# Expert outputs added to the result rows inside the expert loop

## What was changed

The attention rows are stored in the outputs while `merge_and_route` runs. Routing also works out, for each place of each block, its gate and its row in the two outputs; unused places get a row number beyond the end, which the indirect transfers skip. The gate is multiplied in where the two halves of the hidden layer are multiplied. In the loop GpSimd gathers the output rows of an expert's tokens (one indirect transfer for the sample output, then one for the prompt output), VectorE adds the expert's output from PSUM to them, and GpSimd scatters the sums back (two more transfers). The gather of one expert waits until the scatter of the expert before has landed. The store of the blocks, `combine`, and the zero fill are gone. The gather of the first rows and the first load of `w_down` move into the routing block.

```diff
-        zeros = k.cat[:, KD, W:D]
...
-                pool.memset(zeros, 0.0).then_inc(s_zero, 1)
-                pool.wait_ge(s_zero, 1)
-                pool.wait_ge(s_acc, 2)
-                spare = k.ys[EXPERTS * BLOCK:(EXPERTS + SPARE) * BLOCK].rearrange("(p b) (j n) -> p (b j) n", p=P, n=W)
-                pool.dma_start(spare, zeros.unsqueeze(1).to_broadcast([P, SPARE * (D // W), W])).then_inc(s_spare, 16)
...
+                    sp.wait_ge(s_h, i + 1)
+                    to = io["y_sample"].rearrange("b t d -> (b t) d") if ORDER[i] == 0 else k.y_rows[P * (ORDER[i] - 1):P * ORDER[i]]
+                    sp.dma_start(to, k.h[0:rows_of(i), ORDER[i], :]).then_inc(s_start, 16)
...
-                    dve.tensor_tensor(whose[:, j], routing(k, "blocks").unsqueeze(1).to_broadcast([P, T, E + SPARE]),
-                                      block_of[:, j].unsqueeze(2).to_broadcast([P, T, E + SPARE]), ALU.is_equal).then_inc(q_whose, 1)
-
-                chain.link(dve.scalar_tensor_tensor(out=slot_f[:], in0=block_of[:], scalar=float(BLOCK), in1=shift[:], op0=ALU.mult, op1=ALU.add))
-                dve.tensor_copy(k.slots[:], slot_f[:])
+                    choosing.tt(whose[:, j], routing(k, "blocks").unsqueeze(1).to_broadcast([P, T, B]),
+                                block_of[:, j].unsqueeze(2).to_broadcast([P, T, B]), ALU.is_equal)
+                    dve.tensor_tensor(token_of[:, j], whose[:, j].bitcast(F32), routing(k, "token1").unsqueeze(2).to_broadcast([P, T, B]),
+                                      ALU.mult).then_inc(q_whose, 1)
...
-                dve.tensor_copy(k.order[:], k.ps[:, SUM, 0:E + SPARE])
+                found = k.ps[:, SUM, 0:B]
+                dve.tensor_scalar(beyond[:, 0], found, 0.5, float(BEYOND), ALU.is_lt, ALU.mult)
+                chain.link(dve.tensor_scalar(beyond[:, 1], found, NS + 0.5, float(BEYOND), ALU.is_lt, ALU.mult))
+                dve.scalar_tensor_tensor(out=k.order[:, :, 0], in0=found, scalar=-1.0, in1=beyond[:, 0], op0=ALU.add,
+                                         op1=ALU.add).then_inc(q_order, 1)
+                dve.scalar_tensor_tensor(out=k.order[:, :, 1], in0=found, scalar=-(1.0 + NS), in1=beyond[:, 1], op0=ALU.add, op1=ALU.add)
                 dve.wait_ge(q_ex, 2)
                 chain.link(dve.reduce_sum(gsum[:, 0], t32[:], axis=X))
                 chain.link(dve.tensor_scalar(gsum[:, 1], best[:, 3, :], 1.0, None, ALU.add))
                 choosing.tt(gsum[:, 0], gsum[:, 0], gsum[:, 1], ALU.mult)
-                chain.link(dve.reciprocal(k.gates[:, 0, :], gsum[:, 0]))
-                choosing.tt(k.gates[:, 1, :], k.gates[:, 0, :], best[:, 3, :], ALU.mult)
+                chain.link(dve.reciprocal(gates[:, 0, :], gsum[:, 0]))
+                choosing.tt(gates[:, 1, :], gates[:, 0, :], best[:, 3, :], ALU.mult)
+                chain.link(dve.tensor_copy(gate_h[:], gates[:]))
+                choosing.tt(gate_l[:], gates[:], gate_h[:].bitcast(F32), ALU.subtract)
+                for j in range(2):
+                    for n, part in enumerate((gate_h, gate_l)):
+                        ins = dve.tensor_tensor(gate_of[:, j, :, n], whose[:, j].bitcast(F32),
+                                                part[:, j].bitcast(F32).unsqueeze(2).to_broadcast([P, T, B]), ALU.mult)
+                    ins.then_inc(q_gate, 1)
+                dve.wait_ge(q_gs, 1)
+                chain.link(dve.tensor_copy(k.gate[:], k.ps[:, GATE, 0:B]))
+                choosing.tt(k.gate[:], k.gate[:], k.ps[:, GATE, B:2 * B], ALU.add)
...
+            @block.sync
+            def _(sp):
+                sp.dma_start(k.w2, io["w_down"][0, 0].rearrange("(p j) n -> p j n", j=DE // P)).then_inc(k.s_w2, 16)
+
+            @block.gpsimd
+            def _(pool):
+                pool.memset(k.x, 0.0)
+                pool.memset(k.acc, 0.0).then_inc(q_zero, 1)
+                pool.wait_ge(q_zero, 1)
+                pool.wait_ge(q_order, 1)
+                pool.tensor_copy(k.x_row[:], k.order[:, 0, 0:1]).then_inc(q_row, 1)
+                pool.wait_ge(q_row, 1)
+                pool.indirect_dma_start(out=k.x, out_offset=None, in_=k.xn,
+                                        in_offset=bass.IndirectOffsetOnAxis(ap=k.x_row[:], axis=0),
+                                        bounds_check=TOKENS - 1, oob_is_err=False).then_inc(k.s_x, 16)
...
-        def times_up(dve):
-            return dve.tensor_tensor(hid[:], hid[:], k.ps[:, 3, :], ALU.mult)
-
-        def keep_y(act):
-            return act.copy(y[:], k.ps[:, 5:7, :].rearrange("p b n -> p (b n)"))
+        def times_up(dve, e):
+            gate = k.gate[:, e:e + 1] if isinstance(e, int) else k.gate[:, bass.ds(e, 1)]
+            return dve.scalar_tensor_tensor(out=hid[:], in0=hid[:], scalar=gate, in1=k.ps[:, 3, :], op0=ALU.mult, op1=ALU.mult)
+
+        def add_y(dve):
+            return dve.tensor_tensor(y[:], k.ps[:, 5:7, :].rearrange("p b n -> p (b n)"), acc[:], ALU.add)
+
+        def gather_rows(pool, index, landed):
+            pool.indirect_dma_start(out=x[:], out_offset=None, in_=k.xn, in_offset=bass.IndirectOffsetOnAxis(ap=index, axis=0),
+                                    bounds_check=TOKENS - 1, oob_is_err=False).then_inc(landed, 16)
+
+        def gather_sums(pool, at, landed, before, go):
+            pool.indirect_dma_start(out=acc[:], out_offset=None, in_=y_sample, in_offset=bass.IndirectOffsetOnAxis(ap=at[:, 0:1], axis=0),
+                                    bounds_check=NS - 1, oob_is_err=False).then_inc(landed, 16)
+            pool.wait_ge(landed, before + 16)
+            pool.sem_inc(go, 1)
+            pool.indirect_dma_start(out=acc[:], out_offset=None, in_=k.y_rows, in_offset=bass.IndirectOffsetOnAxis(ap=at[:, 1:2], axis=0),
+                                    bounds_check=SEQ - 1, oob_is_err=False).then_inc(landed, 16)
+
+        def scatter_sums(pool, at, landed):
+            pool.indirect_dma_start(out=y_sample, out_offset=bass.IndirectOffsetOnAxis(ap=at[:, 0:1], axis=0), in_=y[:], in_offset=None,
+                                    bounds_check=NS - 1, oob_is_err=False).then_inc(landed, 16)
+            pool.indirect_dma_start(out=k.y_rows, out_offset=bass.IndirectOffsetOnAxis(ap=at[:, 1:2], axis=0), in_=y[:], in_offset=None,
+                                    bounds_check=SEQ - 1, oob_is_err=False).then_inc(landed, 16)
 
...
-                def store(p):
-                    sp.wait_ge(s_yk, p + 2)
-                    sp.sem_inc(s_go, 1)
-                    sp.dma_start(one(ys, p), y[:]).then_inc(s_ys, 16)
-
-                sp.dma_start(w2[:], one(W2, 0)).then_inc(s_w2, 16)
                 load13(1)
                 load13(2)
                 with sp.Fori(1, E - 2) as e:
                     load2(e)
                     load13(e + 2)
-                    store(e - 1)
-                for e in (E - 2, E - 1):
-                    load2(e)
-                    store(e - 1)
-                store(E - 1)
-                sp.wait_ge(s_ys, 16 * (E + 1))
...
+                pool.tensor_copy(y_row[:], k.order[:, 0, :]).then_inc(s_y_row, 1)
+                pool.wait_ge(s_y_row, 1)
+                gather_sums(pool, y_row, s_acc, 0, s_gp)
+                pool.wait_ge(s_xt, 2)
+                pool.tensor_copy(row[:], k.order[:, 1, 0:1]).then_inc(s_row, 1)
+                pool.wait_ge(s_row, 1)
+                gather_rows(pool, row[:], s_x)
+                with pool.Fori(2, E) as e:
                     pool.wait_ge(s_xt, e + 1)
-                    pool.tensor_copy(row[:], k.order[:, bass.ds(e, 1)]).then_inc(s_row, 1)
-                    pool.wait_ge(s_row, e + 1)
+                    pool.tensor_copy(row[:], k.order[:, bass.ds(e, 1), 0]).then_inc(s_row, 1)
+                    pool.wait_ge(s_row, e)
                     pool.sem_inc(s_gp, 1)
-                    pool.indirect_dma_start(out=x[:], out_offset=None, in_=k.xn,
-                                            in_offset=bass.IndirectOffsetOnAxis(ap=row[:], axis=0)).then_inc(s_x, 16)
+                    gather_rows(pool, row[:], s_x)
+                    pool.wait_ge(s_yk, e)
+                    pool.sem_inc(s_gp, 1)
+                    scatter_sums(pool, y_row, s_out)
+                    pool.wait_ge(s_out, 32 * (e - 1))
+                    pool.sem_inc(s_gp, 1)
+                    pool.tensor_copy(y_row[:], k.order[:, bass.ds(e - 1, 1), :].rearrange("p a b -> p (a b)")).then_inc(s_y_row, 1)
+                    pool.wait_ge(s_y_row, e)
+                    pool.sem_inc(s_gp, 1)
+                    gather_sums(pool, y_row, s_acc, (e - 1) * 32, s_gp)
+                pool.wait_ge(s_yk, E)
+                scatter_sums(pool, y_row, s_out)
+                pool.wait_ge(s_out, 32 * (E - 1))
+                pool.tensor_copy(y_row[:], k.order[:, E - 1, :]).then_inc(s_y_row, 1)
+                pool.wait_ge(s_y_row, E)
+                gather_sums(pool, y_row, s_acc, 32 * (E - 1), s_gp)
```

(139 more changed lines are left out.)

9 lines of the change are left out of this document (removed).

## What the kernel has to compute

```python
def hier_moe(x, w_rg, b_rg, w_re, b_re, w1, w3, w2):
    B, T, D = x.shape
    n = B * T
    xf = x.reshape(n, D)
    lg = (xf @ w_rg + b_rg).astype(jnp.float32)
    g = jnp.argmax(lg, axis=-1)
    g_gate = jnp.take_along_axis(jax.nn.softmax(lg, axis=-1), g[:, None], axis=-1)
    le = (xf @ w_re + b_re).astype(jnp.float32).reshape(n, N_GROUPS, EXPERTS_PER_GROUP)
    le_g = jnp.take_along_axis(le, g[:, None, None], axis=1)[:, 0]
    top_v, top_i = lax.top_k(le_g, TOP_K)
    gates = g_gate * jax.nn.softmax(top_v, axis=-1)
    ...
    def run(args):
        xblk, ei = args
        h = jax.nn.silu(xblk @ w1[ei]) * (xblk @ w3[ei])
        return h @ w2[ei]
    ...
    contrib = yb[dest] * gate_s[:, None].astype(yb.dtype)
    return jnp.zeros((n, d), yb.dtype).at[tok_s].add(contrib)
...
        hp = hp + hier_moe(rms_norm(hp, norm2[l]), ...)
        hs = hs + hier_moe(rms_norm(hs, norm2[l]), ...)
```

## Where the time went without the edit

| what | before |
| --- | --- |
| three runs, us | 1906.9, 1907.02, 1898.32 |
| span of the profiled execution, us | 1898.6 |
| TensorE busy | 1635.4 us (86%) |
| VectorE busy | 1292.4 us (68%) |
| ScalarE busy | 855.2 us (45%) |
| GpSimd busy | 383.0 us (20%) |
| moved by DMA | 585.89 MB, mean 309 GB/s |
| mean granted clock of TensorE | 0.923 |

### Profiler output for the unedited kernel

How to read it: one execution, slowest core, us unless ns; L and a number is a source line. 1 busy time by engine, 2 the same in 40 slices (tenths; PEclk the granted TensorE clock), 3 DMA queues, 4 the chain that set the end, 5 groups by cost and what they waited for, 6 DMA issues and landing times. The chain is left out here.

```text
span 1898.6 us, 37282 instructions
## 1 busy us (share of the span) xinstructions
PE 1635.4 (86%) x15058; PEld 1277.9 (67%) x15058; DVE 1292.4 (68%) x1743; ACT 855.2 (45%) x1358; POOL 383.0 (20%) x353
## 2 busy tenths in 40 slices
PE   6879899999478889688889699659999999999990
PEld 3647676788357777456656488448888888888870
DVE  6447342044668787679885555678898898898854
ACT  5341302132122323243434554337878787787750
POOL 0002122200213333223333000001121112221203
PEclk8989999999568999899999899869999999999995
DMA  9539599713878999999999624069999999999947
GB/s 339 186 112 359 220 347 375 292 50 127 303 263 336 383 352 419 384 344 365 379 369 382 247 89 157 28 240 358 400 410 410 403 410 405 410 409 406 407 183 285
DMA packets 108656, 585.89 MB, mean 309 GB/s; under 512 B 14673, under 2 KB 20081, under 8 KB 55537
## 3 DMA queue, kind: packets, MB, share of 16 engines
q0 software_dynamic: 46608, 304.43, 42.0%
q1 hardware_dynamic: 61920, 279.59, 37.5%
HBM read 538.00 MB, written 45.97 MB: 308 GB/s over the span
## 5 line engine op out<-in xcount | busy, mean ns | idle before, releaser
L2309 DVE TENSOR_TENSOR e_l<-first_w,first_h 128x1024 fp32r<-128x1024 f32 x256 | 294.7, 1218 | 9.7 <-ACT first_h L2306 7.4
L2306 ACT CAST first_h<-first_w 128x1024 fp32r<-128x1024 f32 x248 | 242.9, 1053 | 43.0 <-DMA first_w<-in_w_gate 28.2
L2268 PE MATMUL ps<-first_h,e_xh 128*128 128x512 f32 x512 | 205.4, 401 | 3.6 <-DVE e_xl L2318 3.6
L2269 PE MATMUL ps<-e_l,e_xh 128*128 128x512 f32 x512 | 203.0, 396 | 0.0
L2270 PE MATMUL ps<-first_h,e_xl 128*128 128x512 f32 x512 | 200.9, 392 | 0.0
L644 PE MATMUL ps<-wh,xh 128*128 128x512 f32 (+1 forms) x432 | 183.8, 426 | 6.2 <-DVE wl L879 6.2
L2387 POOL COPY e_row<-order 128x1 uint32 x32 | 81.0, 2530 | 513.8 <-PE ps L2276 417.3
L645 PE MATMUL ps<-wl,xh 128*128 128x512 f32 (+1 forms) x432 | 174.8, 405 | 0.0
L646 PE MATMUL ps<-wh,xl 128*128 128x512 f32 (+1 forms) x432 | 174.6, 404 | 0.0
L2315 DVE TENSOR_TENSOR e_l<-e_w,e_h 128x1024 fp32r<-128x1024 f32 x128 | 148.2, 1220 | 8.1 <-ACT e_h L2312 8.1
L387 DVE STREAM_TRANSPOSE first_w<-first_w 128x2048 f32<-128x2048 f32 x53 | 121.4, 2298 | 6.5 <-DMA first_w<-in_cache_k,rows 6.3
(11 more groups left out here) (363 smaller groups left out, 3203.6 us busy)
## 6 DMA issues: line engine op xcount, KB each, us to landing
e_w<-in_w_down SPq DMA_DIRECT2D x32, 2048.0 KB, 9.0
first_w<-in_w_up SPq DMA_DIRECT2D x62, 1024.0 KB, 7.9
first_w<-in_w_gate SPq DMA_DIRECT2D x62, 1024.0 KB, 10.9
cat<-in_w_in SPq DMA_DIRECT2D x8, 2048.0 KB, 13.0
ys_d<-e_y SPq DMA_DIRECT2D x32, 512.0 KB, 10.1
ys_d<-cat POOLq DMA_DIRECT2D x1, 8192.0 KB, 32.6
kT<-in_x_prompt SPq DMA_DIRECT2D x8, 512.0 KB, 8.2
first_w<-in_w_out SPq DMA_DIRECT2D x4, 1024.0 KB, 10.5
```

The costliest lines, as they stand in the source:

```text
L2268: pe.matmul(out, high, w_high, start=first, stop=False)
L2269: pe.matmul(out, high, w_low, start=False, stop=False)
L2306: return act.copy(h13[:, :, kk, :], w13[:, :, kk, :])
L2309: return dve.tensor_tensor(l13[:, :, kk, :], w13[:, :, kk, :], h13[:, :, kk, :].bitcast(F32), ALU.subtract)
```

## On the chip

The kernel now needs 26.8% more time.

The changed kernel takes 2414.02 us (median of four runs, 2411.46 to 2417.21), against 1904.54 us before: a ratio of 1.2677, 95% interval 1.2651 to 1.2704. It is 509 us slower.

A forecast was written before the change was run, and what follows sets the result against it. TensorE and the DMA engines were taken to bound the loop at 17.99 us a round. A 20.5 us chain adds 2.5 us 31 times, 78 us, against 33 saved, plus some 3 for routing: 1950 us, between 1864 and 2005.

The forecast's parts named there:

- What bounds the loop before: In the expert loop, TensorE and the DMA engines were taken as full, one round taking 17.99 us.
- The saving at the end, 33 us: After the loop, the 43 us last stage gives way to a last scatter pair and landing, about 10 us.
- The zero fill: At the kernel's start, the zero fill was taken as overlapped, so nothing was counted for removing it.
- The addition falls into a gap of VectorE: In the loop, VectorE takes the addition from ScalarE in a gap it has; no extra time was counted.
- Bytes do not grow: In the loop, gathers and scatters of about 66 live rows replace a 128-row store, if skipped rows cost nothing.
- The chain that runs once in a round: In each loop round, sums are scattered, landed, gathered and added: about 21 us, taken as 20.5, 2.5 over a round.
- the first gather: In the round's chain, the nearly empty first gather of sums was estimated to land in 3.5 us.
- the second gather: In the round's chain, the second gather of sums follows the first: 1 + 5.5 us, landing estimated at 5.5.
- The scatter pair: In the round's chain, two scatters issued at 0.96 us each, then landed: 5.5 us in the sum.
- the 1.2 ahead of it: First term of the round's sum, 1.2 us, where the chain lists the output added; another 1.2 ends the sum.
- The row numbers: In the round's chain, copying row numbers, 2.5 us on average, and 0.8 us to the gather: 3.3 us.
- The strongest way to the other side: In the loop, skipped rows and half-empty gathers land fast enough for 18 us rounds: 1872 us; no separate chance given.

## Review

### Why the prediction was wrong

The time forecast was 1950 us, and at most 2005; it took 2414.02. Slower was given the larger chance, but the loss forecast was 45 us and the measured one 509, more than ten times as much. From the 1906.9 us then known the terms of the sum give 1955 us, not 1950; that changes nothing here.

- What bounds the loop before: right. TensorE and the DMA engines were full at 18 us a round.
- The saving at the end, 33 us: right. Behind the last expert's output the kernel needs 12.7 us in place of 48.5, which is 35.8 less. The zero fill was worth nothing that shows, as forecast, though it was not tested alone: the first output comes 7.4 us later than before, where I gave the new routing work 3. How much of the 7.4 is routing was not separated.
- The addition falls into a gap of VectorE: right. In the slow ring VectorE is idle ahead of it, which proves little; but in a kernel that kept the addition and the pace of before, VectorE was busy 476.50 of 520 us.
- Bytes do not grow: right, 561.31 MB against 585.89 over the whole kernel.
- The chain that runs once in a round, sums scattered, landed, gathered, added, at 20.5 us: here the prediction failed, in two ways.

The first and larger miss is a link left out. I saw the sums' chain and took the gather of the next expert's rows for free, as it was before. The change put that gather behind the scatter and the gathers of sums in GpSimd's queue, and the trace shows it take them in that order. TensorE turns those rows ahead of the down products, and the down products make the output that the scatter waits for. So the ring was: addition, two scatters, landing, first gather landed, second gather issued, rows gathered and landed, rows turned, down products, addition. It took 37.4 us in one round of the trace, and the 31 rounds from first to last output took 1098.0 us in place of 552.8. With the rows' gather alone issued one round earlier, and the same transfers, the kernel took 2119.56 us, and the 31 rounds 795.7 us, 25.7 each. That link is the main cause of the measured outcome: 294 of the 509 us (0.152 of 0.268, by the ratios to the kernel before timed beside each). The ring also cost clock: TensorE stood idle until the rows came, the granted clock read 0.50 in that stretch (the level of 1.2 GHz), and nine products took 0.43 us each in place of 0.23, some 1.8 us of a round by these rows.

The second miss is the size of the chain that I did see, 25.7 us instead of 20.5. The term that was mis-sized most is the first gather, from the sample output. I gave it 3.5 us as it is nearly empty. It took 7.45 us to land, and 8.35 until the second gather, which waits for it, was issued. It is nearly empty: in the changed kernel it took 1.0% of the DMA engines' time in its stretch, but the weight loads took 98.0% there. At the end of that kernel, with no loads, the same count to the next issue was 3.6 us. The Trainium skill, page "DMA: Bandwidth & Descriptors", section "Anatomy of one DMA", puts about 2 us of fixed time on a DMA that GpSimd issues, mostly the receipt from the target memory. The gather without loads fits that: less the 0.9 us from landing to the next issue, its 3.6 us leave an estimated 2.7, with 1.05 us of GpSimd's instruction in it; behind weight loads 7.45 us were measured.

The other terms were nearer. The scatter pair took 7.4 us from the end of the addition to its landing. The sum has 5.5 for it, or 6.7 with the 1.2 ahead of it; if that 1.2 is the addition, the sum has the addition twice, at both ends. The row numbers took 2.1 us up to the first gather, where the sum has 3.3, and the second gather 6.6 us, where it has 1 + 5.5.

The other 215 us are the sums' round trip. With rows ahead and the sample output's transfers left out, with their wait, a kernel took 1963.73 us; rounds of 17.2 and of 27.7 us stood side by side in it. With three transfers in a round again, but no wait of a gather for a scatter, it took 1899.51 us, the time before within 0.6%. So the work of three transfers costs little, and the 64 us between these two are what the prompt output's round trip cost. The two transfers of the sample output were in no run without their wait, so their work and their wait are not told apart. Leaving them out in the order of the change, which shortens the ring but keeps the rows in it, gave 2179.67 us.

The strongest way to the other side was that skipped rows and half-empty gathers land fast enough for 18 us. It failed on the same term: even without the sample transfers only some rounds kept that pace. In the long rounds the scatter landed 9.2 to 10.6 us after it began, in place of 4.4, or 18.4 us after, where GpSimd's own instruction was held for 9.66 us while VectorE ran its splits.

### What to carry to other kernels

Before you move a result's store into a loop as read, add, write back, draw the ring: follow every engine's queue in order, and ask which unrelated instruction now stands behind the new wait, and who waits for that one. A load for the next round belongs ahead of the wait for this round's result; here that one place was worth 294 us. Then price a small transfer on the ring by the landing it has among the loop's own loads, not by its bytes.

### What the runs showed of the hardware

A skipped row of an indirect transfer moves no data but still leaves a packet. The sample transfers have 64 live rows in all out of 4,096 places each way. With them the kernel counts 118,015 packets, without them 108,799: 9,216 less, which is 64 transfers of 144 packets, 128 rows and 16 more. The two nearly empty gathers above show the same 144. The bytes differ by 0.56 MB, and 64 rows of 4 KB each way are 0.52 MB.

An indirect scatter took GpSimd 1.93 and 1.95 us in the loop and 1.02 and 1.00 us at the end, where VectorE is idle:

```profile
1822.84 4.63 DVE L2357 TENSOR_TENSOR e_l<-cat,e_h 128x1024 fp32r<-128x1024 f32 x4
...
2402.71 1.22 DVE L2373 TENSOR_TENSOR cat<-ps,cat 128x1024 f32<-128x1024 f32 x1 [10.87 <-DMA cat<-out_y_prompt,e_y_row]
2404.76 1.02 POOL L2388 DMA_INDIRECT out_y_sample<-cat,e_y_row  x1 [5.25 <-DVE cat L2373]
2406.09 1.00 POOL L2390 DMA_INDIRECT out_y_prompt<-cat,e_y_row  x1 [0.30 <-issue]
```

The scatter of 1.93 us began at 1823.02, into the first of four of VectorE's splits, subtractions of 1.22 us with both inputs in SBUF. That split ended at 1824.06, the scatter 0.9 us later. In the kernel without the round trip two scatters that began 0.2 us before the end of such a split took 1.10 and 1.09 us. So each ended 0.9 us after the split that was running when it began. The Trainium skill, page "SBUF — State Buffer", section "Summary: rules for kernel authors", states that where a VectorE instruction has two SBUF inputs and the GpSimd one reads SBUF, the second to issue blocks until the first has finished. These rows agree.

Longer holds than one split stood in the traces too: in the kernel with rows ahead and the prompt output alone, scatters of 9.66 us got in only behind the eighth split of a run of twelve and one of 14.20 us behind the twelfth, and in the kernel without the round trip a gather of 13.79 us did so too. What decides between one split and the whole run stays open.
